# Spreading 48 key and value units anew over 17 jobs, and the forget gate's steps with them, in an eight-core hybrid attention layer

## The chip, the cores and the metric

The kernel runs on the eight cores of one Trainium2 chip. Every core computes 128 of the 1024 tokens' output rows; no core talks to another. The metric is the device time of the slowest core in microseconds (us), the median of several executions.

## What is computed

One decoder layer with two attentions side by side. Cut to what matters here:

```python
h = layer_norm(x) * (1 + scale) + shift               # scale, shift, gate = c @ w_ada + b_ada
fq, fk, fv, flog, sq, sk, sv, g_fox, g_swa, m_fox, m_swa = split(h @ w_in)
cum = cumsum(log_sigmoid(flog + b_f))                 # forget gate, one row per head
o_fox = softmax(fq @ fk.T * Dh**-0.5 + cum_q - cum_k, causal) @ fv      # 8 heads of 128
o_swa = softmax(sq @ sk.T * d**-0.5 - slope * dist, window 128, sink) @ sv
y = sigmoid(m_fox) * ((o_fox * silu(g_fox)) @ w_br_fox) + sigmoid(m_swa) * ((o_swa * silu(g_swa)) @ w_br_swa)
out = layer_norm(alpha * x + gate * (y @ w_out)) * ln_g + ln_b
```

Everything is float32 in effect: each operand is split into a high and a low part (float32r), and a product is three matmuls, high by high, high by low, low by high.

## The kernel before

A core needs keys and values of all 1024 tokens but queries, gates and outputs of its own 128 only. So the weights fall into two kinds of pieces of 128x512 elements (256 KB):

- a **unit** piece, `("K", h, c)` or `("V", h, c)`: a quarter of the key or value projection of head h for all tokens, 24 matmuls of 512 columns (L1283). From the main stream there are 52 of them, of which 48 stand in the part that the change deals with.
- an **own** piece, `("own", job, c)`: a sixteenth of a job, a projection of 512 columns for the core's own tokens (L1272 to L1274), 3 matmuls of 512 columns. There are 18 jobs; `sk` and `sv` have 8 pieces each, of 12 matmuls of 256 columns, and count as one job of 16. So 17 times 16 pieces. All jobs accumulate in one PSUM bank, `own_bank`, so the first piece of a job waits until the last job's result is read.

From head 3 to head 6 two further pieces `("gate", ...)` follow each unit. They are weights too, of 256 KB each, but DVE alone uses them (`gate_acc`, L1115).

`make_schedule` (L76) writes the order of all pieces and, behind each piece, the tasks that stand there: attention steps of a head (`v_turn`, `scores`, `p_turn`, `p_v`, `k_out`, `v_out`, and the same with `s_` for the window attention), `own_out` (a job's result leaves `own_bank`), and `fg`, the steps 0 to 29 of the forget gate: log-sigmoid as a series on DVE, a running sum, a split into three parts. `FG_PLACES` (L72) says which steps stand behind which piece: one tuple for each of the four pieces of V of head 1, and in it first the steps behind the unit, then those behind the own pieces after it. The transposes of head 0's values (`v_turn` 0) wait for all 30 steps.

The order of units is fixed. `groups` (L96) says how many own pieces follow each unit: before, the 48 units are spread evenly over the 17 jobs, two for the first job (`fq0`), the sixth (`gf0`) and the twelfth (`m2`), three for each other. A job with three units has runs of 5, 5 and 6 own pieces between units, one with two has two runs of 8.

Each engine walks this list. Weights go through four stages. SP loads two pieces at a time (512 KB, L564) into a ring `w_raw` of three pairs; a pair's buffer is free when both its pieces are taken. ACT copies the high part (`split_hi`, L629, to `w_hi`), DVE subtracts for the low part (`split_lo`, L915, to `w_lo`), both into a ring of four slots and three pieces ahead of PE (`AHEAD`). ACT and DVE first split the piece three places on, then do the tasks of the place:

```python
for p, after in enumerate(tasks_of("scalar")):
    ahead = [q for q in SPLIT_AT[p] if ITEMS[q][0] != "gate"]
    if p < TAIL + AHEAD + 3:
        for q in ahead:
            split_hi(q)
    for task, *args in after:
        if task in tasks:
            tasks[task](*args)
```

The split of the piece three places on waits until PE has used the piece before the present one, so a task behind a piece runs while PE is in that piece. `fg(5)` (L691) is the first Exp of the program, and loads ScalarE's table for it.

Of the kernel before, what the change touches and what calls it, by code (L numbers as in the profile page):

```python
# [9 lines left out]
ACT = mybir.ActivationFunctionType  # L10
# [7 lines left out]
KD = D // P  # L18
# [50 lines left out]
STAGE_LATER = 3  # L69
UNIT_PIECES = 4  # L70
FG_STEPS = 30
FG_PLACES = (((0, 1, 2), (3, 4), (5, 6), (7, 8)), ((9, 10, 11, 12, 13), (14, 15), (16,), (17, 18)),  # L72
             ((19, 20), (21,), (22,)), ((23,), (24,), (25,), (26,), (27, 28, 29)))


def make_schedule():  # L76

    rows = []
    left = list(FILL)

    def put(item, *tasks):
        rows.append((item, list(tasks)))

    def own(*tasks):
        job, c = left[0][1], left[0][2]
        put(left.pop(0), *(([("own_out", job)] if c == JOB_PIECES[job] - 1 else []) + list(tasks)))  # L90

    units = [(kind, h, c) for h in range(1, FOX_HEADS) for kind in "KV" for c in range(UNIT_PIECES)
             if (kind, h) not in (("K", 1), ("V", FOX_HEADS - 1))]

    blocks = len(left) // KD
    groups = []  # L96
    for b in range(blocks):
        count = len(units) * (b + 1) // blocks - len(units) * b // blocks
        groups += [KD * (i + 1) // count - KD * i // count for i in range(count)]
    assert len(groups) == len(units)  # L100
    for n, (unit, width) in enumerate(zip(units, groups)):
        kind, head, c = unit
        early, late = [], []
        steps = FG_PLACES[c] if head == 1 else ()
        if head == 1:
            pass
        elif kind == "K" or head == 2:
            h = 1 if (kind, head) == ("V", 2) else head - 2 if head == 2 else head - 1
            early = {1: [("v_turn", h, 1)]}.get(c, [])
            late = {0: [("v_turn", h, 0)], 1: [("scores", h)], 2: [("p_turn", h), ("k_out", h + 1)] if head == 2 else [("p_turn", h)],  # L110
                    3: [("p_v", h)] if head == 2 else [("k_out", h + 1), ("p_v", h)]}[c]
            if c == 3 and 3 <= head <= 6:
                late = late + [("s_load", head - 3)]
        elif 3 <= head <= 6:
            late = [[("s_turn", head - 3)], [("s_scores", head - 3)], [("s_p_turn", head - 3)], [("s_p_v", head - 3)]][c]
        if c == UNIT_PIECES - 1:
            late = late + ([("v_out", 1)] if (kind, head) == ("K", 2) else [("v_out", head)] if kind == "V" and head > 1 else [])
        put(unit, *[("fg", i) for i in (steps[0] if steps else ())])
        if 3 <= head <= 6:
            r = 2 * (4 * (kind == "V") + c)  # L120
            put(("gate", head - 3, r))
            put(("gate", head - 3, r + 1), *([("gate_out", head - 3)] if r == KD - 2 else []))
        for i in range(width):
            now = [("fg", k) for k in (steps[i + 1] if i + 1 < len(steps) else ())]
            own(*((early if i == 0 else late if i == width - 1 else []) + now))
    assert not left
    for c, tasks in enumerate(([("og_f",)], [("fox_turn", 0), ("swa_turn", 0)],
                               [("fox_turn", 1), ("swa_turn", 1), ("end_load", "m")], [("v_out", 7), ("end_load", "last m")])):
        put(("V", FOX_HEADS - 1, c), *tasks)
    return rows  # L130


SCHEDULE = make_schedule()

LATE_TASKS = {("ys", 0, 4): [("v_turn", 7, 0)], ("ys", 1, 0): [("v_turn", 7, 1)], ("ys", 1, 3): [("scores", 7)],
# [49 lines left out]
def tasks_of(engine):  # L185

    by_position = [[] for _ in ALL]
    for p, (_, after) in enumerate(ALL):
        for task in after:
            by_position[p + (LATER if p >= TAIL else LATER_MID)[engine].get(task[0], 0)].append(task)  # L190
    return [sorted(tasks, key=lambda t: t[0] != "own_out") for tasks in by_position]
# [68 lines left out]
def build(nc):  # L260
# [21 lines left out]
    with ctx:  # L282
        def sb(name, shape, dt=F32, scope=ctx):
            return scope.enter_context(nc.sbuf_tensor(name, shape, dt))
# [20 lines left out]
        var8 = sb("var8", [P, 8])  # L305
# [4 lines left out]
        std8 = sb("std8", [P, 8])  # L310
# [177 lines left out]
        def product_wait(eng, kind, a):  # L488

            if kind in ("K", "V") and a == 0:  # L490
                eng.wait_ge(S["open_used"], KD)
            else:
                eng.wait_ge(S["piece_used"], max(n for i, n in W_INDEX.items() if i[:2] == (kind, a)) + 1)
# [16 lines left out]
        with nc.Block() as block:  # L510
            @block.sync
            def _(sp):
# [6 lines left out]
                def load_start(k):  # L519

                    if k >= RAW_SLOTS:
                        sp.wait_ge(S["start_lo"], k - RAW_SLOTS + 1)
                    dst, (signal, _) = open_pair(k)
                    sp.dma_start(dst, w_start[k].rearrange("p c n -> p (c n)")).then_inc(signal, 16)
# [20 lines left out]
                for _, load, k in sorted(free, key=lambda f: (f[0], f[2])):  # L545
                    load(k)
# [68 lines left out]
            def _(act):  # L615
                own = Chain(act, S["act_step"])

                def split_hi(p):

                    w = W_INDEX[ITEMS[p]]  # L620
                    raw, loaded = raw_piece(p)
                    act.wait_ge(*loaded)
                    if W_BEFORE[w] is not None:
                        act.wait_ge(S["piece_used"], W_BEFORE[w] + 1)
                    elif w < TAIL_W:
                        act.wait_ge(S["open_used"], KD)
                    else:
                        last_v_wait(act, 2)
                    nc.scalar.copy(slot_hi[w_slot(w)], raw).then_inc(S["piece_hi"], 1)  # L629
# [75 lines left out]
                def k_out(h):  # L705
                    if h == 1:
                        act.wait_ge(S["k1_saved"], 2)
                    else:
                        product_wait(act, "K", h)
                    if h:  # L710
                        act.wait_ge(S["s_done"], h)
                    src = staging[:] if h == 1 else U[:, 0:2, :]
                    nc.scalar.copy(k_hi[:], src.rearrange("p a t -> p (a t)")).then_inc(S["k_hi_ready"], 1)
# [167 lines left out]
                for p in range(AHEAD):  # L881
                    split_hi(p)
                k_out(0)
                for p, after in enumerate(tasks_of("scalar")):

                    ahead = [q for q in SPLIT_AT[p] if ITEMS[q][0] != "gate"]
# [6 lines that stand above are left out]
                    if p >= TAIL + AHEAD + 3:  # L893
                        for q in ahead:
                            split_hi(q)
# [759 lines left out]
```

## Time and profile before

| | |
|---|---|
| median of 3 runs | 922.06 us (920.47 to 923.85) |
| the profiled execution | 922.18 us |
| its span on the slowest core, core 1 | 920.6 us |
| spans of the eight cores | 910.7 to 920.6 us |
| PE busy | 845.5 us (92%) |
| DVE, ACT busy | 552.6 us (60%), 428.2 us (47%) |
| HBM traffic over the span | 211 GB/s |

The span runs from the first to the last instruction of the core; the time lies 1.6 us above it. A busy PE counts the modelled end of each matmul, so what PE loses is read from the starts of its instructions. The first 180 us are the normalisation, the conditioning and the first units; from 180 to 786 us PE works through the list described above; the rest is the output projections.

### The profile page before, as it was taken

What the parts mean: (1) busy time and instruction counts of PE and PEld (TensorE: products, weight loads), DVE (VectorE), ACT (ScalarE), POOL (GpSimd) and SP (SyncE); (2) the same over time, 40 slices, a digit from 0 to 9 for tenths busy, and PEclk for the clock granted to TensorE, in tenths of its full rate; (3) what the DMA queues carried; (4) which work ended last, traced back from release to release, by engine and by line L of the source; (5) the groups of instructions that cost most, each with busy time, mean ns of one, the idle gap of its engine ahead of it and who ended that gap; (6) DMA issues with size and microseconds to landing.
All of it is one profiled execution on the core that took longest, in us unless ns stands there. A gap on an engine that the chain in (4) does not pass through costs nothing.

```text
span 920.6 us, 14254 instructions; the slowest of 8 cores (910.7 to 920.6 us)
## 1 busy us (share of the span) xinstructions
PE 845.5 (92%) x4332; PEld 652.7 (71%) x4332; DVE 552.6 (60%) x803; ACT 428.2 (47%) x722; POOL 72.5 (8%) x71
## 2 busy tenths in 40 slices
PE   3889999988999999999999899999999999898883
PEld 1366666666778887777787687878787888686662
DVE  3546665356553346676566556765665453688996
ACT  2522322243553345545445445555545553567761
POOL 1000000000000000000000000000000000355651
PEclk9989999989999999999999999999999999999997
DMA  7999976325445346776666476857576456999971
GB/s 219 334 332 334 305 239 207 117 94 180 138 137 162 106 156 191 234 204 206 194 219 217 154 213 215 244 181 229 181 238 203 150 162 218 323 318 317 338 243 46
DMA packets 52202, 195.58 MB, mean 212 GB/s; under 512 B 6160, under 2 KB 8856, under 8 KB 49824
## 3 DMA queue, kind: packets, MB, share of 16 engines
q1 hardware_dynamic: 44096, 181.52, 62.5%
q10 hardware_dynamic: 8032, 13.15, 4.3%
q8 instruction: 37, 0.61, 0.3%
q14 instruction: 37, 0.30, 0.1%
HBM read 188.88 MB, written 5.77 MB: 211 GB/s over the span
## 4 chain that ended last, share of the span: by engine, by line
PE 70%; DVE 10%; DMA 9%; issue 5%; ACT 4%; SPq 1%; DVEq 0%; ACTq 0%
PE units L1283 31%; PE own_bank L1272 6%; PE own_bank L1274 5%; PE own_bank L1273 5%; DMA w_raw<-w_main 5%; DVE w_lo L915 3%; PE turn_bank L1297 3%; DMA x_raw<-x_turned 3%; PE units L1272 2%; PE units L1274 2%; PE units L1273 2%; ACT w_hi L629 2%; DMA ada_ring<-w_ada_tiles 1%; PE score_banks L1267 1%; PE own_bank L1283 1%
## 5 line engine op out<-in xcount | busy, mean ns | idle before, releaser
L915 DVE TENSOR_TENSOR w_lo<-w_raw,w_hi 128x512 fp32r<-128x512 f32 x333 | 223.3, 695 | 186.6 <-ACT w_hi L629 185.5
L629 ACT CAST w_hi<-w_raw 128x512 fp32r<-128x512 f32 x335 | 199.0, 621 | 212.1 <-PE units L1283 101.0
L1283 PE MATMUL units<-h_hi,w_hi 128*128 128x512 f32 x480 | 157.2, 409 | 4.7 <-DVE w_lo L915 2.7
L1283 PE MATMUL units<-h_lo,w_hi 128*128 128x512 f32 x480 | 152.5, 399 | 0.0
L1283 PE MATMUL units<-h_hi,w_lo 128*128 128x512 f32 x480 | 152.1, 398 | 0.0
L1272 PE MATMUL own_bank<-w_hi,h_hi 128*128 128x512 f32 (+1 forms) x288 | 115.9, 402 | 19.0 <-DVE w_lo L915 17.6
L1273 PE MATMUL own_bank<-w_lo,h_hi 128*128 128x512 f32 (+1 forms) x288 | 111.4, 387 | 0.0
L1274 PE MATMUL own_bank<-w_hi,h_lo 128*128 128x512 f32 (+1 forms) x288 | 111.3, 387 | 0.0
L1283 PEld LDWEIGHTS units<-h_lo,w_hi 128*128 128x128 f32 x480 | 91.4, 190 | 22.3
L1283 PEld LDWEIGHTS units<-h_hi,w_lo 128*128 128x128 f32 x480 | 91.0, 190 | 22.3
L1283 PEld LDWEIGHTS units<-h_hi,w_hi 128*128 128x128 f32 x480 | 87.6, 191 | 23.9 <-issue 6.2
L1272 PEld LDWEIGHTS own_bank<-w_hi,h_hi 128*128 128x128 f32 x288 | 54.6, 190 | 42.6 <-issue 32.2
L1274 PEld LDWEIGHTS own_bank<-w_hi,h_lo 128*128 128x128 f32 x288 | 54.9, 191 | 12.0
L1273 PEld LDWEIGHTS own_bank<-w_lo,h_hi 128*128 128x128 f32 x288 | 54.9, 190 | 10.5 <-issue 1.0
L1115 DVE SCALAR_TENSOR_TENSOR gate_acc<-w_raw,c_sb,gate_acc 128x512 f32<-128x512 f32 x60 | 45.0, 750 | 23.8 <-DMA w_raw<-w_main 20.5
L672 ACT ACTIVATE h_hi<-work,mod 128x1024 fp32r<-128x1024 f32 x16 | 18.4, 1152 | 52.5 <-DVE work L969 52.5
L603 POOL TENSOR_TENSOR late_r<-late_f,late_r 128x512 fp32r<-128x512 f32 x21 | 31.4, 1498 | 138.6 <-ACT late_r L629 138.6
L609 POOL MEMSET v_hi<- 128x512 f32 x4 | 2.1, 528 | 493.5 <-PE turn_bank L1274 493.5
L629 ACT CAST late_r<-late_f 128x512 fp32r<-128x512 f32 x53 | 30.5, 620 | 16.1 <-PE units L1274 12.8
L915 DVE TENSOR_TENSOR w_lo<-late_f,w_hi 128x512 fp32r<-128x512 f32 x35 | 34.1, 1004 | 5.9 <-ACT w_hi L629 5.3
L915 DVE TENSOR_TENSOR late_r<-late_f,late_r 128x512 fp32r<-128x512 f32 x32 | 31.7, 1023 | 7.7 <-ACT late_r L629 7.4
L1272 PE MATMUL units<-late_r 128*128 128x512 f32 x62 | 26.2, 422 | 6.9 <-DVE late_r L915 5.8
(279 smaller groups left out, 1202.7 us busy)
## 6 DMA issues: line engine op xcount, KB each, us to landing
w_raw<-w_main SPq DMA_DIRECT2D x208, 512.0 KB, 4.6
late_f<-w_main SPq DMA_DIRECT2D x50, 512.0 KB, 14.1
ada_ring<-w_ada_tiles SPq DMA_DIRECT2D x11, 2048.0 KB, 16.9
ada_more<-w_ada_tiles SPq DMA_DIRECT2D x5, 2048.0 KB, 17.5
x_raw<-x_turned SPq DMA_DIRECT2D x8, 1024.0 KB, 17.5
staged<-staging ACTq DMA_DIRECT2D x18, 256.0 KB, 2.4
w_raw<-w_start SPq DMA_DIRECT2D x8, 384.0 KB, 19.1
late_f<-staged ACTq DMA_DIRECT2D x12, 256.0 KB, 14.0
```

What stands on the lines that cost most here:

```text
L603: nc.gpsimd.tensor_tensor(slot_lo[w_slot(w)], raw, slot_hi[w_slot(w)].bitcast(F32), ALU.subtract).then_inc(S["pool_lo"], 1)
L609: nc.gpsimd.memset(kz_hi.bitcast(F32), 0.0)
L629: nc.scalar.copy(slot_hi[w_slot(w)], raw).then_inc(S["piece_hi"], 1)
L672: nc.scalar.activation(h_hi[:, k, :], work[:, k % 2, :], ACT.Identity, bias=mod[:, 0, k:k + 1]).then_inc(S["h_hi_ready"], 1)
L915: tt(slot_lo[w_slot(w)], raw, slot_hi[w_slot(w)].bitcast(F32), ALU.subtract).then_inc(S["piece_lo"], 1)
L1115: ins = stt(out=gate_acc[:], in0=raw, scalar=c_sb[:, r:r + 1], in1=gate_acc[:], op0=ALU.mult, op1=ALU.add)
L1267: return nc.tensor.transpose(dst, src, ident[:])
L1272: mm(dst, s_hi, m_hi_, start=start, stop=False, skip_group_check=True)
L1273: mm(dst, s_hi, m_lo_, start=False, stop=False, skip_group_check=True)
L1274: return mm(dst, s_lo, m_hi_, start=False, stop=stop, skip_group_check=True)
L1283: last = mm(banks[a], w, h[:, k, halves[a]], start=(k == 0 and part == 0), stop=(stop and part == 2))
L1297: last = mm(T[g:g + 32, 0:2 * P], c_sb[:, r:r + 1].broadcast_to([P, 32]), ada_tile(k)[:, r, :], start=(r < 4), stop=(r >= KD - 4), skip_gr ...
```

## The change

The spread over jobs is now a table: three units for `fq0` and `fq1`, two for `sq0`, for `sk` with `sv`, and for `gs0`, three for each of the other twelve jobs. `FG_PLACES` is written anew for it, with one tuple more behind most units since the runs are shorter. A small Exp on `std8` (8 columns, its result is not used) stands on ACT ahead of the list.

```diff
 FG_STEPS = 30
-FG_PLACES = (((0, 1, 2), (3, 4), (5, 6), (7, 8)), ((9, 10, 11, 12, 13), (14, 15), (16,), (17, 18)),
-             ((19, 20), (21,), (22,)), ((23,), (24,), (25,), (26,), (27, 28, 29)))
+FG_PLACES = (((0, 1, 2), (3,), (4,), (5,), (6,)), ((7, 8, 9, 10, 11, 12), (13,), (14,), (15,), (16,)),
+             ((17, 18, 19, 20), (21,)), ((22, 23), (24,), (25,), (26,), (27,), (28, 29)))
+
+
+UNITS_OF_JOB = [3, 3, 2, 2, 2] + 12 * [3]
...
-    blocks = len(left) // KD
     groups = []
-    for b in range(blocks):
-        count = len(units) * (b + 1) // blocks - len(units) * b // blocks
+    for count in UNITS_OF_JOB:
         groups += [KD * (i + 1) // count - KD * i // count for i in range(count)]
...
                 k_out(0)
+                nc.scalar.activation(var8[:], std8[:], ACT.Exp)
                 for p, after in enumerate(tasks_of("scalar")):
```

The code below the table stands two lines further down after the change (L915 is L917), ACT's code one line (L629 is L630). Three places of the order, each before and then after.

DVE from the low part of `fq0`'s fourth piece on; `fq_...` are the tiles of the gate's steps, `w_lo` the low parts of weights. Before:

```order
L915 TENSOR_TENSOR w_lo<-w_raw,w_hi 128x512
L1015 SCALAR_TENSOR_TENSOR fq_z<-turn_bank,bf,fg_a 8x256 x2
L1018 SCALAR_TENSOR_TENSOR fq_a<-fq_z 104x256
L915 TENSOR_TENSOR w_lo<-w_raw,w_hi 128x512
L1020 TENSOR_SCALAR fq_z<-fq_z 104x256
L915 TENSOR_TENSOR w_lo<-w_raw,w_hi 128x512
L1022 TENSOR_SCALAR fq_t<-fq_e 104x256
L1024 RECIPROCAL fq_t<-fq_t 104x256
L915 TENSOR_TENSOR w_lo<-w_raw,w_hi 128x512 x6
L1026 TENSOR_TENSOR fq_a<-fq_e,fq_t 104x256
```

After:

```order
L917 TENSOR_TENSOR w_lo<-w_raw,w_hi 128x512
L1017 SCALAR_TENSOR_TENSOR fq_z<-turn_bank,bf,fg_a 8x256 x2
L917 TENSOR_TENSOR w_lo<-w_raw,w_hi 128x512
L1020 SCALAR_TENSOR_TENSOR fq_a<-fq_z 104x256
L917 TENSOR_TENSOR w_lo<-w_raw,w_hi 128x512 x2
L1022 TENSOR_SCALAR fq_z<-fq_z 104x256
L917 TENSOR_TENSOR w_lo<-w_raw,w_hi 128x512 x2
L1024 TENSOR_SCALAR fq_t<-fq_e 104x256
L1026 RECIPROCAL fq_t<-fq_t 104x256
L1028 TENSOR_TENSOR fq_a<-fq_e,fq_t 104x256
```

The reciprocal has left the run of own pieces and stands beside the second unit; the step that waits for Exp (L1020, now L1022) has two low parts more ahead of it.

ACT just ahead of the list; `k_hi` is head 0's key, `fg_a` the first forget gate tile. Before:

```order
L629 CAST w_hi<-w_raw 128x512 x3
L713 CAST k_hi<-units 128x1024
L629 CAST w_hi<-w_raw 128x512
L686 COPY fg_a<-score_banks 8x512
L689 COPY fg_a<-turn_bank 8x512
```

After:

```order
L630 CAST w_hi<-w_raw 128x512 x3
L714 CAST k_hi<-units 128x1024
L885 ACTIVATE var<-std 128x8
L630 CAST w_hi<-w_raw 128x512
L687 COPY fg_a<-score_banks 8x512
L690 COPY fg_a<-turn_bank 8x512
```

The new Exp stands ahead of the first four steps' copies.

DVE around job `gf0`, between the scores of head 2 (`neg_max`) and the output of head 2 (`o_fox`); `gate_acc` is the sum over gate pieces. Before:

```order
L1071 TENSOR_REDUCE neg_max<-score_banks 128x1
L915 TENSOR_TENSOR w_lo<-w_raw,w_hi 128x512 x9
L1115 SCALAR_TENSOR_TENSOR gate_acc<-w_raw,c_sb,gate_acc 128x512 x2
L1076 RECIPROCAL row_inv<-row_sum 128x1
L1080 TENSOR_TENSOR pt_lo<-score_banks,pt_hi 128x512 x2
L915 TENSOR_TENSOR w_lo<-w_raw,w_hi 128x512 x9
L1115 SCALAR_TENSOR_TENSOR gate_acc<-w_raw,c_sb,gate_acc 128x512 x2
```

After:

```order
L1073 TENSOR_REDUCE neg_max<-score_banks 128x1
L917 TENSOR_TENSOR w_lo<-w_raw,w_hi 128x512 x7
L1117 SCALAR_TENSOR_TENSOR gate_acc<-w_raw,c_sb,gate_acc 128x512 x2
L1103 TENSOR_TENSOR gfx<-own_bank,gfx 128x512
L1078 RECIPROCAL row_inv<-row_sum 128x1
L1082 TENSOR_TENSOR pt_lo<-score_banks,pt_hi 128x512 x2
L917 TENSOR_TENSOR w_lo<-w_raw,w_hi 128x512 x6
L1117 SCALAR_TENSOR_TENSOR gate_acc<-w_raw,c_sb,gate_acc 128x512 x2
```

Between two pairs of gate pieces there are now six and seven low parts (one unit and 5 or 6 own pieces), where there were nine (one unit and 8).

## Rows read from the trace of the kernel before

**Rows 1.** The page of the profiled execution: its head, and the loads of weight pairs.
```profile
span 920.6 us, 14254 instructions; the slowest of 8 cores (910.7 to 920.6 us)
...
w_raw<-w_main SPq DMA_DIRECT2D x208, 512.0 KB, 4.6
```

**Rows 2.** Windows of core 1: us, PE, PEld, DVE, ACT, POOL busy (x), PEclk, DMA share, GB/s.
```profile
180.00:235.00 55.00, 46.96 (x174) 34.81 (x173) 32.89 (x54) 20.67 (x34) 0.00 (x0) 0.91 0.39 122
...
235.00:388.00 153.00, 148.96 (x793) 125.55 (x793) 78.09 (x119) 73.03 (x123) 0.00 (x0) 1.00 0.52 163
```

**Rows 3.** Timeline of PE: start, duration, line, operation, tiles, form, count, [idle before].
```profile
179.81 0.63 PE L1283 MATMUL units<-h_hi,w_hi 128*128 128x512 f32 x2
...
211.41 0.62 PE L1283 MATMUL units<-h_hi,w_hi 128*128 128x512 f32 x2
...
217.00 0.39 PE L1272 MATMUL own_bank<-w_hi,h_hi 128*128 128x512 f32 x1
...
241.08 0.39 PE L1272 MATMUL own_bank<-w_hi,h_hi 128*128 128x512 f32 x1
```

**Rows 4.** Timeline of PE, own pieces 3 to 6 of fq0, and unit V of head 1, piece 3.
```profile
187.52 0.40 PE L1272 MATMUL own_bank<-w_hi,h_hi 128*128 128x512 f32 x1
...
189.37 0.47 PE L1272 MATMUL own_bank<-w_hi,h_hi 128*128 128x512 f32 x1 [0.98 <-DVE w_lo L915]
...
191.85 0.47 PE L1272 MATMUL own_bank<-w_hi,h_hi 128*128 128x512 f32 x1 [1.56 <-DVE w_lo L915]
...
194.46 0.77 PE L1272 MATMUL own_bank<-w_hi,h_hi 128*128 128x512 f32 x1 [1.68 <-DVE w_lo L915]
...
223.06 0.70 PE L1283 MATMUL units<-h_hi,w_hi 128*128 128x512 f32 x2 [1.84 <-DVE w_lo L915]
```

**Rows 5.** Window of core 1, the 5 us behind the wait that ended at 223.06.
```profile
223.00:228.00 5.00, 4.94 (x15) 3.92 (x16) 2.85 (x4) 0.00 (x0) 0.00 (x0) 0.66 0.66 196
```

**Rows 6.** Timeline of ACT in the first two jobs.
```profile
180.36 0.58 ACT L689 COPY fg_a<-turn_bank 8x512 f32<-8x512 f32 x1 [3.37 <-PE turn_bank L1364]
...
188.69 1.28 ACT L691 ACT_TABLE_LOAD   x1 [1.70 <-DVE fq_a L1018]
189.99 0.42 ACT L691 ACTIVATE fq_e<-fq_a 104x256 f32<-104x256 f32 x1
...
209.64 1.14 ACT L629 CAST w_hi<-w_raw 128x512 fp32r<-128x512 f32 x2 [1.70 <-DMA w_raw<-w_main]
...
217.78 1.05 ACT L693 ACTIVATE fg_e<-fg_e 8x1024 f32<-8x1024 f32 x1
```

**Rows 7.** Timeline of DVE in the first two jobs.
```profile
192.01 1.75 DVE L1024 RECIPROCAL fq_t<-fq_t 104x256 f32<-104x256 f32 x1
...
207.32 0.42 DVE L1032 SCALAR_TENSOR_TENSOR fq_acc<-fq_acc,fq_t 104x256 f32<-104x256 f32 x1
207.66 0.68 DVE L915 TENSOR_TENSOR w_lo<-w_raw,w_hi 128x512 fp32r<-128x512 f32 x1
...
220.06 2.27 DVE L1045 TENSOR_TENSOR_SCAN fg_acc<-ones,fg_a 8x1024 f32<-8x1024 f32 x1
...
233.34 1.21 DVE L1049 TENSOR_TENSOR fg_z<-fg_z,cum_rows 8x1024 f32<-8x1024 f32 x1
```

**Rows 8.** Timeline of PE, first matmul of job sv behind job sk.
```profile
306.03 0.35 PE L1272 MATMUL own_bank<-w_hi,h_hi 128*128 128x256 f32 x1 [0.89 <-ACT staging L772]
```

**Rows 9.** Timelines of ACT (one row) and PE, runs of eight in gf0 and m2.
```profile
369.52 2.29 ACT L629 CAST w_hi<-w_raw 128x512 fp32r<-128x512 f32 x4 [2.29 <-PE own_bank L1274]
...
371.08 0.47 PE L1272 MATMUL own_bank<-w_hi,h_hi 128*128 128x512 f32 x1 [1.75 <-DVE w_lo L915]
...
573.75 0.47 PE L1272 MATMUL own_bank<-w_hi,h_hi 128*128 128x512 f32 x1 [0.74 <-DVE w_lo L915]
```

**Rows 10.** Spans and granted clock of the cores: the next slowest.
```profile
core 0: 919.2 us, clock 0.977
```

**Rows 11.** Timeline of PE, first own piece behind unit V of head 4, piece 2.
```profile
507.29 0.48 PE L1272 MATMUL own_bank<-w_hi,h_hi 128*128 128x512 f32 x1 [1.25 <-DVE w_lo L915]
```

## Prediction

> **What bounds the kernel.** I read the page first, then the busy times of stretches, then PE's timeline from 180 us on, and last ACT's and DVE's where PE stood still. The page gives a span of 920.6 us on the slowest core [rows 1]. The execution took 922.18 us, so 1.6 us lie outside the span; the median of the runs is 922.06, and the sum is made against 922.18. From 180 to 235 us PE is busy for 47.0 of 55 us at a granted clock of 0.91, from 235 to 388 us for 149.0 of 153 at 1.00, and DMA moves only 122 and 163 GB/s [rows 2]. So PE bounds this part, and what can be won are its gaps.
>
> Start to start, a unit takes 217.00 − 211.41 = 5.59 us so one of its 24 matmuls 0.233, and an own piece, three matmuls of the same width, 0.70 [rows 3]. From the first unit (179.81) to the first own piece behind the fifth (241.08) stand five units and 26 own pieces [rows 3]: 5 × 5.59 + 26 × 0.70 = 46.2 us of work in 61.3 us. **15.1 us** are lost there, with the forget gate's steps.
>
> The mechanism is in the next rows. During a unit ACT and DVE split three pieces ahead. They cover 3 × 0.70 = 2.1 us behind the unit, while the fourth piece, which waits for the unit's slot, needs 0.62 us of ACT, 0.70 of DVE and about 0.15 until PE runs. That leaves about 0.6 us, and any more work on ACT or DVE inside a run of own pieces stops PE; beside a unit it is free. In `fq0` four matmuls in sequence start 1.85, 2.48 and 2.61 us apart instead of 0.70 [rows 4]. In that time ACT waits for a step of DVE, loads the Exp table for 1.28 us and does the Exp [rows 6], and DVE does a reciprocal of 1.75 us [rows 7]. Two more gaps follow steps 21 and 22 (a copy on ACT of 1.05 us [rows 6], the running sum on DVE of 2.27 [rows 7]): unit V(1,3) starts after 1.84 us of idleness [rows 4], and behind it the clock falls to 0.66 over 5 us, two thirds of full speed on average, so part of it at 1.2 GHz [rows 5]. That costs 5 × (1 − 0.66) = 1.7 us.
>
> **The change, part by part.** No matmul is added or removed. Low parts, steps and gate pieces stay what they are, and SP's queue carries as many pairs, in another order; on ACT's queue the stores and loads of results only shift. Added is one Exp of 8 columns with its table load.
>
> *1. The first two jobs.* I follow the new order with the old durations.
> - Dummy Exp: 1.28 for the table and some 0.2 on ACT, ahead of two copies. The second of these starts at 180.36 after 3.37 us of idleness [rows 6], so the 1.5 us are hidden. What it pushes back is the low part of the fourth piece, which PE wants just before 187.52 [rows 4]. If the cover were gone it would cost 1.5.
> - Step 4 now stands behind one more low part. The fifth piece, which waited 1.15 us (1.85 − 0.70 [rows 4]), gets its low part after step 3 and waits 0.6. Then comes V(1,1), no longer behind table and Exp: 0.2.
> - Steps 7 to 12 need 1.75 for the reciprocal and 0.3 to 0.5 each for the others, 3.7 with little gaps 4.2, beside a unit of 5.59: nothing. Steps 13 to 16, one for each own piece: DVE needs 0.94 us a piece (207.32 step, 207.66 next low part: 0.34 for the step, 0.60 for the split [rows 7]), PE 0.70; over four pieces this eats the slack: 0.1.
> - Steps 17 to 20 beside V(1,2): some 4 us, nothing. Step 21, 1.05 on ACT [rows 6], still stands inside a run, and the piece behind it is late by 0.65.
> - Steps 22 and 23, 2.27 and 1.21, beside V(1,3). They start late, since the pair split ahead of them is requested only when own piece 13 of `fq0` is taken and lands some 4 us later: before, ACT did such a copy at 209.64 after waiting 1.70 us for the load [rows 6]. They end about 1 us behind the unit: 0.2, and the chain of 24 and 25 behind it (1.05 on ACT, 1.21 on DVE [rows 7]) costs 1.1 + 1.05.
> - Steps 26 to 29 beside K(2,0): nothing. They end some 4 us before `v_turn` 0 asks for them.
>
> Sum 3.9 us of waits, and for a fall of the clock behind 24 and 25 a quarter of 1.7, 0.4. Gain 15.1 − 3.9 − 0.4 = **10.8 us**. Bounds: 13 if the chain hides, 5.9 if the chains run over by half again (5.9 of waits) and the clock falls twice (3.3).
>
> *2. Heads 0 and 1.* Before, job `sk` ended with job `sv` right behind it, and PE waited until ACT had read `own_bank`: 0.89 idle, 1.05 start to start [rows 8]. Now every job ends ahead of a unit, which hides the read: 1.05 won. The four long runs in `sq0` and `gs0` have no gate pieces, and of the pairs a run of eight needs, all but the last are requested before it; `v_out` 1, which waits behind a copy that waits for a load, may cost 0.1 more. Gain **1.0** (bounds −1 and 2).
>
> *3. The runs of eight in `gf0` and `m2`.* There two gate pieces stand ahead of eight own ones. PE idles 1.75 and 0.74 us [rows 9], with the start about 1.9 and 0.9. The ACT copy ahead of the first, at 369.52, had been idle for 2.29 us, put down to PE; but PE ran without a pause until 371.08 − 1.75 = 369.33, so the slot was free and it was the load. With runs of 5 and 6 the ring of three pairs is enough: the runs of 5 and 6 with gates elsewhere lose nothing for this. Gain **2.8** (0.9 to 3.5).
>
> *4. Which core is slowest.* Core 1 also waited around 507, 1.25 us in the row shown [rows 11], from a gate piece that landed late; core 0 is 1.4 us shorter [rows 10]. If this does not recur, the slowest core gains up to 1.4 more: **0.7**.
>
> 922.18 − 10.8 − 1.0 − 2.8 − 0.7 = **906.9 us**.
>
> On the table load, the row shows 1.28 us, and the Exp starts 1.30 us after the load's start [rows 6]. "ScalarE: Activation LUTs" of the Trainium skill (What ACT_TABLE_LOAD costs) puts a drain of about 1.38 us behind it, 2.66 in all. By that rule the old cost would be 1.4 larger and the sum about 905.5; the trace does not agree, the next instruction starts at once.
>
> **Rivals.**
> - *The chains run over* (0.15). The steps are bound by waits between ACT and DVE, and each that stays in a run stops PE. For it: both places with 21 and with 24, 25 keep such a run. Against it: the six longest steps now have a unit. Waits 3.9 × 1.5 = 5.9 and two falls 3.3: gain 5.9 in place of 10.8, time 911.8.
> - *The waits of `gf0` move into the long runs* of `sq0` and `gs0` (0.06): 4 × 1.9 = 7.6 us, time 914.5. Against it: no gates there, and DMA at half its time [rows 2].
> - *The table does not stay* (0.03): a load for another function ahead of step 5 would bring the 1.28 us back, 908.2. Against it: copies follow the load at 188.69 with no further load.
> - *A slower kernel* (0.02). Place: the same four runs of eight. A pair takes 4.6 us to land in the median [rows 1], which is also what the one of 369.5 took, and it cost 1.9. Each microsecond more costs one for each of the two pairs that a run can wait for. To lose the gain of 15.3 and 0.3% more, each run must cost 4.5, so the landing must rise above 4.6 + (4.5 − 1.9)/2 = 5.9 us in all four. At 6.3 us the time is 922.18 − 15.3 + 4 × 5.3 = 928.
> - *A gain hidden anyway* (0.02): the tail after 786 us would wait for the same loads at the same time, 922. Against it: these loads are requested by the pieces before, so they move too.
>
> **How the numbers follow.** The forecast has 0.72 and its own range 903.5 to 910.5 from the bounds of parts 1 to 3. The range for 8 in 10 reaches to the first rival: 903 to 912. The measurement can tell 0.3%, 2.8 us, from no change: faster is all but the last two rivals, 0.96; within 0.3% 0.02; slower 0.02.
>
> **What would show it.** In the new trace: the Exp on `fq_a` with no load ahead of it; PE from the first unit to the fifth and 26 own pieces in 50 to 52 us instead of 61.3; no wait on `staging` behind `sk`; no gap in `gf0` and `m2`; from 589 us on the same pattern as before, some 15 us earlier. It is wrong if PE waits in `sq0` or `gs0` by over 1 us a run, or if the tail grows.

## The result, and the profile after

| | before | after |
|---|---|---|
| median of 6 runs each, same chip | 921.26 us | 913.13 us |
| ratio, 95% interval | | 0.9908 [0.9891, 0.9925] |
| span of the profiled execution, core 1 | 920.6 us | 911.6 us |
| mean of the eight spans | 916.3 us | 906.1 us |

The change gains 8.1 us in the medians where 15.3 were forecast, and 913.1 lies just above the range of 903 to 912. In some executions the cores of one die show a lower clock and the time is some per cent longer; the medians count them, the ratios and their intervals leave them out. The head of the page and the loads, to hold against [rows 1], and the slowest core:

```profile
span 911.6 us, 14253 instructions; the slowest of 8 cores (901.2 to 911.6 us)
...
w_raw<-w_main SPq DMA_DIRECT2D x208, 512.0 KB, 4.6
```

```profile
core 1: 911.6 us, clock 0.977
```

The slowest core is still core 1, and 9.0 us shorter. Loads take the same 4.6 us in the median. The stretches of core 1 that answer to [rows 2], and one stretch of 5 us in head 0's output (us, PE, PEld, DVE, ACT, POOL busy, PEclk, DMA share, GB/s):

```profile
179.00:236.00 57.00, 53.69 (x227) 41.27 (x226) 37.65 (x60) 25.45 (x40) 0.00 (x0) 1.00 0.49 148
236.00:388.00 152.00, 147.78 (x782) 124.60 (x781) 80.72 (x123) 72.58 (x123) 1.00 (x2) 0.99 0.56 173
272.00:277.00 5.00, 4.95 (x15) 3.98 (x16) 0.69 (x1) 0.43 (x1) 0.00 (x0) 0.68 0.39 110
```

PE is now busy for 53.7 of 57 us in the first two jobs, where it was for 47.0 of 55. What was won there is plain. From 236 to 388 us it stands as before, at a clock of 0.99 instead of 1.00, and the third row shows why: there is a new fall to 0.68.

**The first two jobs.** PE's timeline, the first, second, fifth and sixth unit (179.12, 189.20, 221.15, 230.68) and each wait of over 0.3 us between them, as in [rows 3] and [rows 4]:

```profile
179.12 0.62 PE L1285 MATMUL units<-h_hi,w_hi 128*128 128x512 f32 x2
...
188.26 0.47 PE L1274 MATMUL own_bank<-w_hi,h_hi 128*128 128x512 f32 x1 [0.58 <-DVE w_lo L917]
...
189.20 0.70 PE L1285 MATMUL units<-h_hi,w_hi 128*128 128x512 f32 x2
...
207.55 0.47 PE L1274 MATMUL own_bank<-w_hi,h_hi 128*128 128x512 f32 x1 [0.35 <-DVE w_lo L917]
...
217.41 0.47 PE L1274 MATMUL own_bank<-w_hi,h_hi 128*128 128x512 f32 x1 [0.53 <-DVE w_lo L917]
...
219.31 0.47 PE L1274 MATMUL own_bank<-w_hi,h_hi 128*128 128x512 f32 x1 [0.96 <-DVE w_lo L917]
...
221.15 0.70 PE L1285 MATMUL units<-h_hi,w_hi 128*128 128x512 f32 x2 [0.89 <-DVE w_lo L917]
...
230.68 0.71 PE L1285 MATMUL units<-h_hi,w_hi 128*128 128x512 f32 x2
```

Five units and 26 own pieces take 230.68 − 179.12 = 51.6 us instead of 61.3, with 46.2 of work and 0.36 for the four transposes of `v_turn` 0, which now stand ahead of the sixth unit: 5.0 us lost instead of 15.1. ACT shows why the first waits went; this answers to [rows 6]:

```profile
175.19 1.28 ACT L885 ACT_TABLE_LOAD   x1
176.49 0.21 ACT L885 ACTIVATE var<-std 128x8 f32<-128x8 f32 x1
...
177.23 0.58 ACT L687 COPY fg_a<-score_banks 8x512 f32<-8x512 f32 x1
179.38 0.58 ACT L690 COPY fg_a<-turn_bank 8x512 f32<-8x512 f32 x1 [1.56 <-PE turn_bank L1366]
...
188.55 0.42 ACT L692 ACTIVATE fq_e<-fq_a 104x256 f32<-104x256 f32 x1 [1.55 <-DVE fq_a L1020]
```

Table load and dummy stand while PE is in the forget gate's projection (`turn_bank` at L1366), just ahead of the first unit. The Exp on `fq_a` at 188.55 has no load ahead of it.

**Head 0's output.** PE between `p_v` 0 and unit V of head 2, piece 0, and ACT at the same time:

```profile
269.37 0.27 PE L1276 MATMUL turn_bank<-v_hi,pt_lo 128*128 128x128 f32 x1
272.05 1.19 PE L1285 MATMUL units<-h_hi,w_hi 128*128 128x512 f32 x2 [2.42 <-ACT scratch L722]
273.04 1.05 PE L1285 MATMUL units<-h_lo,w_hi 128*128 128x512 f32 x2
```

```profile
269.89 0.62 ACT L630 CAST w_hi<-w_raw 128x512 fp32r<-128x512 f32 x1 [2.07 <-DMA w_raw<-w_main]
270.42 0.59 ACT L773 ACTIVATE staging<-own_bank 128x512 f32<-128x512 f32 x1
270.90 1.00 ACT L722 COPY scratch<-units 128x1024 f32<-128x1024 f32 x1
```

PE stands still for 2.42 us until ACT has copied the last values of head 1 out of the bank (`v_out` 1, L722, 270.90). ACT had been idle for 2.07 us, waiting for a load, to split at 269.89 a piece that lies three places on, which PE would not need for another unit. Behind that split stand the read of `own_bank` and the copy, and all three come after `p_v` 0 has ended. The request of that pair on SP's queue, and its time to landing (minimum, median, maximum of this one):

```profile
264.38 0.33 SPq L565 DMA_DIRECT2D w_raw<-w_main  x1
...
DMA to landing us min/median/max: 5.4/5.4/5.4
```

It was requested at 264.38, inside the run of eight, and landed 5.4 us later. When PE goes on, its matmuls run at about half speed for some 3 us (a pair of them takes 1.05 us at 273.04, 0.63 elsewhere; PEclk 0.68 over 5 us), as if the wait were charged twice. The wait is there on all eight cores, 1.6 to 3.3 us of idleness, the fall of the clock on six.

The kernel before has the same wait, and short. There a run of six stands ahead of `p_v` 0; ACT and PE:

```profile
279.04 0.62 ACT L629 CAST w_hi<-w_raw 128x512 fp32r<-128x512 f32 x1 [1.70 <-DMA w_raw<-w_main]
```

```profile
281.20 0.70 PE L1283 MATMUL units<-h_hi,w_hi 128*128 128x512 f32 x2 [0.53 <-ACT scratch L721]
```

From start to start PE lost 0.8 us here before and loses 2.5 now, in the mean of the eight cores.

**Where the waits lie.** For one number a stretch, I take every interval between starts of neighbouring matmuls, subtract the usual interval of that kind, and add up what exceeds 0.06 us; mean of the eight cores, us:

| stretch | before | after |
|---|---|---|
| A: first unit to own piece 10 of `fq1` | 14.7 | 4.8 |
| B: from there to unit V of head 2, piece 1 | 2.0 | 4.6 |
| C: to unit K of head 3, piece 0 (`sk` and `sv`) | 1.4 | 0.3 |
| D: to V of head 3, piece 0 (`gf0`) | 3.2 | 1.8 |
| E: to V of head 4, piece 0 | 4.5 | 5.6 |
| F: to V of head 5, piece 1 (`m2`) | 6.5 | 4.8 |
| G: to V of head 7, piece 3 | 9.4 | 9.9 |
| sum | 41.7 | 31.9 |

The sum falls by 9.8 and the mean span by 10.2 us, so this table accounts for the result. The tail after it is 135.2 us in both.

### The profile page after: what moved, and what is told of

It is laid out like the page before. It is cut to its first block, busy times and chain, and to the rows that moved or that the text cites. A ratio compares the mean times of both kernels' runs of the same rounds, so it can differ in the third digit from the quotient of the medians.

```text
span 911.6 us, 14253 instructions; the slowest of 8 cores (901.2 to 911.6 us)
## 1 busy us (share of the span) xinstructions
PE 842.9 (92%) x4332; PEld 650.7 (71%) x4332; DVE 552.6 (61%) x803; ACT 427.0 (47%) x721; POOL 70.4 (8%) x71
## 4 chain that ended last, share of the span: by engine, by line
PE 74%; DVE 8%; DMA 7%; issue 5%; ACT 4%; SPq 1%; ACTq 1%; DVEq 0%
PE units L1285 33%; PE own_bank L1274 7%; PE own_bank L1276 6%; PE own_bank L1275 6%; DMA w_raw<-w_main 4%; PE turn_bank L1299 3%; DMA x_raw<-x_turned 3%; DVE w_lo L917 3%; PE units L1274 2%; ACT w_hi L630 2%; PE units L1275 2%; PE units L1276 2%; PE own_bank L1285 2%; DVE late_r L917 1%; PE score_banks L1269 1%
## 5 line engine op out<-in xcount | busy, mean ns | idle before, releaser
L917 DVE TENSOR_TENSOR w_lo<-w_raw,w_hi 128x512 fp32r<-128x512 f32 x333 | 222.8, 692 | 186.7 <-ACT w_hi L630 184.4
L630 ACT CAST w_hi<-w_raw 128x512 fp32r<-128x512 f32 x335 | 200.0, 623 | 205.9 <-PE units L1285 103.7
L1274 PE MATMUL own_bank<-w_hi,h_hi 128*128 128x512 f32 (+1 forms) x288 | 115.1, 400 | 12.2 <-DVE w_lo L917 11.7
L1274 PEld LDWEIGHTS own_bank<-w_hi,h_hi 128*128 128x128 f32 x288 | 54.5, 189 | 33.8 <-issue 23.3
L630 ACT CAST late_r<-late_f 128x512 fp32r<-128x512 f32 x53 | 30.5, 622 | 17.1 <-PE units L1276 12.8
L917 DVE TENSOR_TENSOR w_lo<-late_f,w_hi 128x512 fp32r<-128x512 f32 x35 | 33.7, 991 | 7.6 <-ACT w_hi L630 7.0
L917 DVE TENSOR_TENSOR late_r<-late_f,late_r 128x512 fp32r<-128x512 f32 x32 | 32.8, 1057 | 8.0 <-ACT late_r L630 7.7
L630 ACT CAST w_hi<-late_f 128x512 fp32r<-128x512 f32 x47 | 27.7, 622 | 10.5 <-PE own_bank L1276 4.6
```

The source lines that it names most:

```text
L917: tt(slot_lo[w_slot(w)], raw, slot_hi[w_slot(w)].bitcast(F32), ALU.subtract).then_inc(S["piece_lo"], 1)
L1274: mm(dst, s_hi, m_hi_, start=start, stop=False, skip_group_check=True)
```

## The experiments

Every ratio is to the kernel before, measured on the same chip. A to G are the stretches of the table above, again as means of the eight cores of one execution. They scatter: A is 4.8 us for the change here, 5.5 when it ran again (e10), and 6.2 in e5, whose order is the same up to there.

### Part 1 taken apart: e1, e2, e3, e8

e1 is the kernel before with only the dummy:

```diff
                 k_out(0)
+                nc.scalar.activation(var8[:], std8[:], ACT.Exp)
```

> The kernel before with the small Exp ahead of the list and nothing else. Theory (each part of the gain comes from a wait of PE in the first two jobs): the 1.28 us table load leaves the path between the fifth and the seventh piece of fq0, and with it perhaps the fall of the clock behind those waits: from the first unit to the first own piece behind the fifth 58 to 60 us in place of 61.3, time 1.3 to 3 us below before. Rival (ACT had slack there, and the chain of steps alone set the waits): 61 us, no change.

919.15 us, ratio 0.9959 [0.9944, 0.9973]. The Exp of `fq_a` (ACT) and PE's waits around it:

```profile
185.55 0.42 ACT L691 ACTIVATE fq_e<-fq_a 104x256 f32<-104x256 f32 x1 [1.74 <-DVE fq_a L1019]
```

```profile
186.20 0.47 PE L1273 MATMUL own_bank<-w_hi,h_hi 128*128 128x512 f32 x1 [0.99 <-DVE w_lo L916]
...
187.42 0.48 PE L1273 MATMUL own_bank<-w_hi,h_hi 128*128 128x512 f32 x1 [0.28 <-DVE w_lo L916]
...
190.02 0.47 PE L1273 MATMUL own_bank<-w_hi,h_hi 128*128 128x512 f32 x1 [1.66 <-DVE w_lo L916]
```

The time is 4.1 us below the kernel before on that chip (923.29), more than the 1.3 to 3 expected. No load stands ahead of the Exp. Of the three waits of [rows 4], 0.98, 1.56 and 1.68, the middle one is 0.28 now: that was the load. The one behind it, for the reciprocal, stays (1.66). A falls from 14.7 to 11.7.

e2 is the kernel before with the dummy and the new table of steps, on the old spread:

```diff
-FG_PLACES = (((0, 1, 2), (3, 4), (5, 6), (7, 8)), ((9, 10, 11, 12, 13), (14, 15), (16,), (17, 18)),
-             ((19, 20), (21,), (22,)), ((23,), (24,), (25,), (26,), (27, 28, 29)))
+FG_PLACES = (((0, 1, 2), (3,), (4,), (5,), (6,)), ((7, 8, 9, 10, 11, 12), (13,), (14,), (15,), (16,)),
+             ((17, 18, 19, 20), (21,)), ((22, 23), (24,), (25,), (26,), (27,), (28, 29)))
...
+                nc.scalar.activation(var8[:], std8[:], ACT.Exp)
```

> The old spread of units (two for fq0, gf0 and m2) with the new places of the forget gate's steps and the small Exp. Theory (the placing of the steps beside units makes most of the gain): waits in the first two jobs fall from 15 to 5 to 7 us, none of 2 us or more in sq0 ahead of V(2,0), the waits of gf0 and m2 stay; time 8 to 10 us below before, as good as the whole change. Rival (the shorter runs of own pieces in fq0 are what hides the steps): waits stay above 10 us, time at most 4 us below before.

914.95 us, 0.9924 [0.9896, 0.9951]; A is 8.95, neither the 5 to 7 of the theory nor the rival's 10. The long steps 7 to 12 stand beside the same unit as in the change, but start late. ACT and PE:

```profile
193.86 0.62 ACT L629 CAST w_hi<-w_raw 128x512 fp32r<-128x512 f32 x1 [1.57 <-DMA w_raw<-w_main]
```

```profile
200.08 0.47 PE L1273 MATMUL own_bank<-w_hi,h_hi 128*128 128x512 f32 x1 [1.59 <-DVE w_lo L916]
```

Behind a run of eight ACT waits 1.57 us for a load. DVE's split comes after it, and the steps after that, 4.6 us behind the start of their unit (195.19 against 190.63); in the change it is 2.4 us (191.59 against 189.20), and no wait follows.

e8 is the new spread alone, with the old table of steps and no dummy:

```diff
+UNITS_OF_JOB = [3, 3, 2, 2, 2] + 12 * [3]
...
-    for b in range(blocks):
-        count = len(units) * (b + 1) // blocks - len(units) * b // blocks
+    for count in UNITS_OF_JOB:
```

> The new spread of units with the old placing of the steps (the old tuples behind the pieces of the shorter runs) and no small Exp. Theory (the runs of 5 in place of 8 help in the first two jobs only together with steps placed beside units, but the waits of gf0 and m2 go by the spread alone): waits in the first two jobs 9 to 13 us, V(2,0) waits 2 us and loses 1.5 to the clock, time 0 to 4 us below before. Rival (the spread alone makes the gain): waits in the first two jobs at most 6 us, time 8 us below before.

916.51 us, 0.9933 [0.9908, 0.9957]; A is 11.2, and B 3.4, as the theory had it (9 to 13, and a wait of 2 us ahead of V(2,0)).

e3 is the change without the dummy:

```diff
                 k_out(0)
-                nc.scalar.activation(var8[:], std8[:], ACT.Exp)
```

> The change without the small Exp. The table load then comes with step 5. Theory (in the new order step 5 stands beside V(1,1), and the copies behind it have 5 us to spare): PE's starts in fq0 as after the change within 0.2 us, time the same as after. Rival (the load still delays a copy that PE needs): 1.3 us slower than after.

914.58 us, 0.9921 [0.9894, 0.9949]. A is 6.05 against 4.8. Where the load stands now (ACT), DVE's next split, and PE's wait that the change does not have:

```profile
185.15 1.28 ACT L692 ACT_TABLE_LOAD   x1 [1.53 <-DVE fq_a L1019]
186.44 0.42 ACT L692 ACTIVATE fq_e<-fq_a 104x256 f32<-104x256 f32 x1
```

```profile
187.47 0.69 DVE L916 TENSOR_TENSOR w_lo<-w_raw,w_hi 128x512 fp32r<-128x512 f32 x1 [1.80 <-ACT w_hi L630]
```

```profile
194.38 0.47 PE L1273 MATMUL own_bank<-w_hi,h_hi 128*128 128x512 f32 x1 [0.62 <-DVE w_lo L916]
```

The load is back ahead of the Exp, and the wait that comes with it is not where I looked for it, in the first run, but 8 us later, in the run behind the second unit. ACT's next split stands behind the load and the Exp, DVE waits 1.80 us for it, and so the steps beside that unit start 3.7 us behind the unit (189.49 against 185.82) instead of 2.4, and DVE enters the next run behind time. From start to start PE loses 1.1 us there, the same on all eight cores, and nothing there in the change. That is what shows the cost; the difference of 6.05 and 4.8 alone would be within the scatter of A, and the time of the whole kernel can't tell it either (0.9921 here, 0.9908 for the change). That the dummy would be worth nothing on the new order was wrong by the waits.

Together: by A, the dummy on the old order is worth 3.0, the new steps with it 2.7 more (8.95), the spread 4.1 more (4.8). The spread alone gives 3.5. None of the three would have done it by itself: long steps beside a unit are covered in full only if the loads ahead of that unit are in time, and the short runs see to that (e2). The times of e2, e3, e8 and the change have intervals that overlap, so this reckoning rests on the waits, not on the times.

### Part 2: e4 and e5

e4 is the change with `v_out` 1 moved: it stood behind the last own piece of `sq0`, with `own_out` and `p_v` 0, at the end of a run of eight; now it stands a run earlier, behind piece 7 of `sq0`, with `p_turn` 0 and `k_out` 1.

```diff
-            late = {0: [("v_turn", h, 0)], 1: [("scores", h)], 2: [("p_turn", h), ("k_out", h + 1)] if head == 2 else [("p_turn", h)],
+            late = {0: [("v_turn", h, 0)], 1: [("scores", h)], 2: [("p_turn", h), ("k_out", h + 1)] + ([("v_out", 1)] if kind == "K" else []) if head == 2 else [("p_turn", h)],
...
-            late = late + ([("v_out", 1)] if (kind, head) == ("K", 2) else [("v_out", head)] if kind == "V" and head > 1 else [])
+            late = late + ([("v_out", head)] if kind == "V" and head > 1 else [])
```

> The change, with v_out of head 1 moved on ACT from behind the last piece of sq0 to behind its eighth piece, ahead of K(2,3). Theory (V(2,0) waits because v_out stands behind a copy that waits for a late pair, and the clock falls behind that wait): the 2.4 us of idleness ahead of V(2,0) and the 1.5 us behind it go, V(2,0) starts within 0.2 us of the end of p_v 0, time 3 to 4 us below after (about 909 where after is 913). Rival (the pairs are late anyway, and the wait only moves to the next piece that needs one): a wait of 2 us appears in sk or at V(2,1), time as after.

909.73 us, 0.9862 [0.9824, 0.9899]. ACT and PE at the same place as above:

```profile
260.29 1.03 ACT L722 COPY scratch<-units 128x1024 f32<-128x1024 f32 x1
...
271.80 0.62 ACT L630 CAST w_hi<-w_raw 128x512 fp32r<-128x512 f32 x1 [2.09 <-DMA w_raw<-w_main]
```

```profile
271.26 0.28 PE L1276 MATMUL turn_bank<-v_hi,pt_lo 128*128 128x128 f32 x1
271.38 0.68 PE L1285 MATMUL units<-h_hi,w_hi 128*128 128x512 f32 x2
```

The copy of `v_out` 1 stands at 260.29. ACT waits for the late load as in the change (2.09 us, there 2.07), and PE doesn't: the unit starts 0.12 us after the start of the last matmul of `p_v` 0, the usual distance of these, at full clock. B falls from 4.6 to 0.7. So it was not the landing by itself that cost, but what was queued behind the split that waited for it.

e5 leaves the tasks where the change has them, and gives `sq0` a third unit, the last job two:

```diff
-UNITS_OF_JOB = [3, 3, 2, 2, 2] + 12 * [3]
+UNITS_OF_JOB = [3, 3, 3, 2, 2] + 11 * [3] + [2]
```

> The change with three units in sq0 and two in the last job, m7, where there are no gate pieces either; v_out where the change has it. Theory (the wait at V(2,0) comes from the run of eight own pieces ahead of p_v 0, which puts the load that v_out stands behind 5.6 us after its request and too late): with a run of six the wait falls from 2.4 us to 0.8 as in the kernel before, the fall of the clock behind it goes, and m7 adds under 1 us: PE's waits 3 us less than after, time about 910. Rival (the wait hangs on v_out's place alone, whatever the run): still 2 us or more at V(2,0), time as after.

906.86 us, 0.9828 [0.9795, 0.9861]. B is 0.6: with a run of five ahead of `p_v` 0 in place of eight the pair is there in time, with `v_out` 1 unmoved; ACT goes from its splits to the copy (260.93) without waiting for a load. The read of `own_bank` for `sq0` (0.5 us on ACT) has moved away from this place too, since the job ends a unit later, so the shorter run isn't the only difference. But it is a second way to take the wait away. The time fell by more than the 3 us expected, and more than B explains: D to G are 19.6 against 22.1 in the change, and the first unit of this execution starts 1.7 us earlier in the mean, as it does in e6 and e8 with quite other orders. The 6.3 us between e5 and the change are thus not the price of the one wait.

### The chain of steps 22 to 25: e6, e11, e10

e6 is e4 with the steps from 22 on at earlier places: 22 and 23 at the end of the run behind V of head 1, piece 2, 24 and 25 beside unit piece 3, 26 to 29 at the end of the run behind it:

```diff
-             ((17, 18, 19, 20), (21,)), ((22, 23), (24,), (25,), (26,), (27,), (28, 29)))
+             ((17, 18, 19, 20), (21,), (), (), (), (), (22, 23)), ((24, 25), (), (), (), (), (26, 27, 28, 29)))
```

> v_out of head 1 early as in e4, and the last steps of the forget gate moved: 22 and 23 one place ahead, behind the last piece of fq0, so that DVE does not stand behind a late pair first; 24 and 25 beside V(1,3); 26 to 29 behind the last piece ahead of K(2,0). Theory (these waits come from 1 us steps inside a run): the waits of 1.2 and 1.1 us at own pieces 3 and 4 of fq1 go, waits in the first two jobs fall from 4.8 to about 2 us, time 2.5 to 3 us below e4. Rival (the chain is too long for its unit and stops PE one place later): waits there stay at 4 us or more, time as e4.

902.93 and 903.8 us in two executions: 0.9795 [0.9755, 0.9835]. All waits of PE over 0.15 us on core 1 from the first to beyond the sixth unit:

```profile
185.66 0.47 PE L1274 MATMUL own_bank<-w_hi,h_hi 128*128 128x512 f32 x1 [0.58 <-DVE w_lo L917]
...
204.96 0.47 PE L1274 MATMUL own_bank<-w_hi,h_hi 128*128 128x512 f32 x1 [0.34 <-DVE w_lo L917]
...
234.49 0.47 PE L1274 MATMUL own_bank<-w_hi,h_hi 128*128 128x512 f32 x1 [0.21 <-DVE w_lo L917]
```

The waits of 0.96 and 0.89 us behind the chain are gone, and A is 2.15. Two times are few, so it ran again as e11, beside the change itself as e10.

> e6 again, since few of its executions could be compared. 903 to 904 if the 10 us below the change are real; were e6's two times a matter of that chip, 908 to 910, the change less v_out 1 (3.4 us) and no more.

904.15 us, 0.9829 [0.9801, 0.9857].

> The change itself again, on the same chip as e9 and e11. 912 to 914, 8 to 10 us below the kernel before; waits between unit V(1,0) and unit V(2,1) 9.4 us in the mean of the cores, 4.6 of them from own piece 10 of fq1 to V(2,1).

911.89 us, 0.9913 [0.9887, 0.9940]; A 5.5 and B 4.6. On one chip the change gains 7.8 and e11 15.5 us: the gain that was forecast for the change, and a kernel that beats both before and after.

### The window scores: e7, a miss

In every version so far PE waits 1 to 2 us at four places: behind the unit that follows `s_scores`. e7 is e6 with this task two pieces earlier:

```diff
-            own(*((early if i == 0 else late if i == width - 1 else []) + now))
+            soon = [t for t in late if t[0] == "s_scores"]
+            own(*((early if i == 0 else soon if i == width - 3 else [t for t in late if t not in soon] if i == width - 1 else []) + now))
```

> As e6, and the window attention's scores (s_scores) two own pieces earlier in their run, four times. Theory (the first own piece behind those units waits because DVE did the scores after waiting for the gate pieces' pair, and ACT's copy stands behind the Exps): the waits of 1.0 to 2.1 us at sq1 0, m0 10, m3 5, m6 0 fall below 0.5, and falls of the clock behind them go; PE's waits 5 to 7 us less than e6, time 4 to 7 us below e6. Rival (the scores only take their time from the run ahead): waits of the same sum appear at the unit ahead, time as e6.

908.41 us, 0.9855 [0.9824, 0.9887]: no gain, and above e6 by some 5 us on the same chip; e11's interval, on another chip, overlaps with this one. The waits are clearer than the times: at the four places they come to 11.2 us against 7.6 in e6. The chain of waits on its slowest core, core 4, at the end of that run (start, us, what):

```profile
398.95 1.08 ACT scratch L855 x4
...
400.14 1.28 ACT L770
401.44 0.61 ACT gfx L770
...
402.14 0.46 DVE gfx L1104
...
402.75 0.69 DVE w_lo L918
...
403.69 0.77 PE own_bank L1275
404.45 0.43 PE own_bank L1276
```

The four Exps of the window scores now stand ahead of the Sigmoid of `own_out` on ACT, which has to load its table (1.28) and run (0.61); DVE's product waits for it, the next low part for DVE, PE for that. PE stands still for 2.9 us and then does its matmuls at half speed (0.43 each instead of 0.233). The wait was moved, and at three of the four places made longer; in `m3`, where no `own_out` stands behind the scores, it fell from 2.0 to 0.9 us.

### Both remedies: e9

e9 is e6 with the spread of e5.

> The early chain (e6) together with three units for the third job and two for the last (e5). Theory: they take away different waits (the chain of steps 22 to 25 in fq1, 3.1 us; the wait ahead of unit V(2,0), which the early v_out already removed, and the waits for pairs in gs0 and the tail's jobs). With v_out 1 moved, the spread has only the difference left that e5 showed behind V(2,1): D to G 19.6 us of waits in e5 against 22.2 in e6. So 2 to 3 us below e6: 900 to 901. Rival: only the wait ahead of V(2,0) was what e5 gained, and both together give e6's time, 903 to 904.

903.29 us, 0.9820 [0.9794, 0.9846], beside e11's 904.15 on the same chip. The waits come to 23.3 us against 24.3, but the tail is 136.8 us against 134.8, and nothing is left that this measurement can tell. My two to three microseconds did not come. The rival fits. What e5 gained over e4 isn't settled by it; the two ran on different chips, 0.9828 and 0.9862 with intervals that overlap.

## Why the prediction was wrong

The sign was right, and the mechanism of its largest term held; the size of the sum was not. On core 1, forecast against found:

| part | forecast | found, waits of core 1 |
|---|---|---|
| 1, first two jobs (A) | 10.8 | 15.2 − 5.1 = 10.1 |
| 2, heads 0 and 1 (B, C) | 1.0 | 3.2 − 5.0 = −1.8 |
| 3 and 4, from `gf0` on (D to G) | 2.8 + 0.7 | 26.8 − 25.5 = 1.3 |
| start and tail | 0 | −0.6 |
| span | 15.3 | 9.0 |

**Part 1 held, nearly step by step.** The dummy is hidden: the second copy behind it still waits for PE, 1.56 us instead of 3.37. The fifth piece was to wait 0.6 and waited 0.58 of idleness (0.8 from start to start), V(1,1) 0.2 and 0.24. Steps 13 to 16 cost 0.2 (forecast 0.1), step 21 cost 0.6 (0.65), the chain of 24 and 25 cost 1.21 and 1.14 (1.1 and 1.05). The late start of 22 and 23 cost 0.3 in the mean, but 0.7 on core 1 (0.2). What else is short of 10.8 are amounts of 0.1 to 0.2 at unit borders, which I had not counted. The clock fell behind this chain on one core of eight here and not on core 1, but on four when the change ran again and on six in e5, so it was luck that core 1 kept its clock. e6 shows that 2.7 us of the 4.8 that are left can still be had.

On the load: it takes 1.28 us, and the next instruction of ACT starts 1.29 to 1.30 us after the load's start, before the change and after it, at every load. The drain of 1.38 us that the Trainium skill puts behind a load ("ScalarE: Activation LUTs", What ACT_TABLE_LOAD costs) is in none of these traces.

**Part 2 failed, and it is the step of the prediction that was wrong.** It said that "of the pairs a run of eight needs, all but the last are requested before it" and that `v_out` 1 "may cost 0.1 more". Neither holds. Three pairs were requested inside the run, at 264.38 one that took 5.4 us, when I had taken 4.6, the median. And the price of what waits behind such a pair isn't the rest of one small delay but all of it, since the copy is on the path of the unit: 2.5 us in the mean of the cores (1.9 to 3.5) where it was 0.8 before, and 1.5 more on average for the clock. The wait was there in the kernel before, so the term could have been worked out from it. PE's wait of over 1 us in `sq0` is the sign that I had named for being wrong. e4 and e5 both remove it. With it gone B and C come to 1.0 in e4 against 3.4 before, 2.4 won where 1.0 was forecast; 0.8 of it is what was lost there before. The 1.05 us between `sk` and `sv` were won as forecast (C: 1.4 to 0.3).

The rival "the waits of `gf0` move into the long runs" (0.06) named this place and almost this cause, and I argued it down with the same wrong sentence about requests. It came true in one run of four, with 4 us instead of 1.9, so that its time, 914.5, lies near the measured one by chance. In the other three PE waits for 0.5 us at most. The first rival's 911.8 is as near, and by chance too: it had 5.9 us of waits and 3.3 for the clock in the first two jobs, and core 1 has 5.1 and no fall there. Asking for each long run what stands behind its last splits would have found the one.

**Part 3 held at its own two places, and new waits took most of it back.** In `gf0` the long wait of [rows 9] shrank; PE again:

```profile
356.20 0.48 PE L1274 MATMUL own_bank<-w_hi,h_hi 128*128 128x512 f32 x1 [0.48 <-DVE w_lo L917]
...
369.02 0.47 PE L1274 MATMUL own_bank<-w_hi,h_hi 128*128 128x512 f32 x1 [0.78 <-DVE w_lo L917]
```

"The runs of 5 and 6 with gates elsewhere lose nothing" was a bit too good: 0.48 and 0.78 idle, at places that had 0.21 and 1.75 before. In `m2` no wait is left. From start to start, in the mean of the cores, `gf0` gains 1.4 us and `m2` 1.2, 2.6 together where 2.8 were forecast. But in `m0` a unit now waits behind a run of five, on seven cores of eight (0.6 in the mean), because ACT waited 1.90 us for a load:

```profile
486.23 0.70 PE L1285 MATMUL units<-h_hi,w_hi 128*128 128x512 f32 x2 [1.13 <-DVE w_lo L917]
```

And E grew by 1.1 us (by 0.5 when the change ran again). With the other spread the product of `own_out` for `gf1` (0.60 us of DVE) stands just ahead of the window scores on DVE, where it didn't before, and PE waits behind them:

```profile
412.09 0.48 PE L1274 MATMUL own_bank<-w_hi,h_hi 128*128 128x512 f32 x1 [1.67 <-DVE w_lo L917]
```

That is 1.9 us over all cores in the mean, start to start, against 1.3 for the same task before. In e5 and e9 the product stands behind a later unit than the scores, as it did before, and the wait is back at its old size (1.4), which fits this cause. Moving the borders of jobs moves each `own_out` against every attention step. I had looked only at the places where a wait was, not at those where one could arise.

**Part 4 did not come.** The late gate piece of [rows 11] did not recur: behind that unit core 1 has one wait of 0.81 us where it had 1.25 and 1.99. But another stood in for it on the same core, in `m3`, where all cores wait behind the window scores and core 1 waits longest:

```profile
596.24 0.77 PE L1274 MATMUL own_bank<-w_hi,h_hi 128*128 128x512 f32 x1 [2.01 <-DVE w_lo L917]
```

The slowest core gained less (9.0) than the mean of the cores (10.2), and lies 5.5 us above that mean where it lay 4.3 above it; a term for "this one won't recur" ought to have been 0.

Part 2 alone doesn't close the gap: e4, without that wait, is at 909.7, still 2.8 above the forecast of 906.9. By the table that lies for the most part in parts 3 and 4 (2.2 short), the rest in part 1 (0.7).

**What stays open.** Whether e5's spread is better than the change's once `v_out` 1 is moved; the remaining 5 to 6 us in E and 10 in G, in part at the window scores; and why a wait of the same length brings the clock down on some cores and not on others.

## What to carry to other kernels

Before giving a wait on a load a small price, walk down the waiting engine's queue and ask of each instruction behind it who needs its result next: a prefetch three places ahead of its use held up a copy that the next unit could not start without. Take such a copy out of the queue's danger, or shorten the stretch in which the ring runs dry; either took B from 4.6 to under 1 us. The first brought the ratio from 0.9908 to 0.9862, half as much again as the change itself had gained, with intervals that overlap a little; the second to 0.9828, with other waits changed as well. When borders of jobs move, list all the tasks that now meet on one engine, not only the ones that met before; and give long side work the longest cover there is, here a unit of 5.6 us.

## What the runs showed that I had not expected

- Inside a run of own pieces, where a pair of pieces is used up in 1.4 us, loads of 512 KB took 3.6, 5.4, 5.2 and 3.7 us from issue to landing (requests at 262.97, 264.38, 265.78 and 268.77), around a median of 4.6 us over the kernel. For the ring the highest counts. "DMA: Bandwidth & Descriptors" of the Trainium skill (Anatomy of one DMA) has 2.0 us plus the bytes over 436 GB/s for a DMA that GpSimd issues, by which 512 KB would be an estimated 3.2 us; all four rows are above it.
- A wait of 2 to 3 us costs up to twice as much: behind it matmuls took 0.43 us instead of 0.233, for 3 us in the change's head 0 (granted clock 0.50 from 272 to 275 us on core 1), and for 15 matmuls in e7 (granted clock 0.51 from 403.6 to 410 us, half speed, the lower of the two levels, 1.2 GHz, for nearly all of it), so 15 × 0.2 = 3 us more.
- The dummy adds no table load: with it and without it (e3) the new order has 21 on each core. The kernel before has 23, and so has e2 with its old spread, while the new spread alone (e8) has 21. So which tasks meet at a border of jobs also sets how often ScalarE has to change between Exp and Sigmoid.
